# A two-block transformer kernel on one core: which expert weights are asked for before the experts begin, where they are put, and in which order

## Chip, core and metric

One core of one Trainium2 chip runs the whole program. The metric is the device time of one execution in microseconds (us), as the median of several runs. Engines are named as in the profile: PE is the matrix engine, PEld its weight load, DVE, ACT and POOL the vector, scalar and general engines, SP the engine whose queue issues nearly all DMAs here.

## What is computed

256 tokens of width 1024, all in f32. A first block of two hybrid layers (a gated recurrence and a sparse attention), then a second block: a mixer with a chunked recurrence and a "fox" attention, and a mixture of 64 experts, of which each token takes two. The change touches the second block only. Cut to what matters:

```python
y_mix = jnp.concatenate([y_rw.astype(x.dtype), y_fox.astype(x.dtype)], axis=-1)
x = x + y_mix @ w_out[l]
h = rms_norm_2(x, norm_ffn_w[l])
...
g_logits = (xt @ rg_w + rg_b).astype(jnp.float32)
g_sel = jnp.argmax(g_logits, axis=-1)
top_p, top_i = lax.top_k(jax.nn.softmax(e_logits, axis=-1), TOP_K)
...
hid = jax.nn.silu(xblk @ w_gate[e]) * (xblk @ w_up[e])
return hid @ w_down[e]
...
y = jnp.sum(yb[dest].reshape(M, TOP_K, D_) * gates[..., None].astype(yb.dtype), axis=1)
```

An expert has three matrices, gate and up (1024x512) and down (512x1024), 2 MB (2,097,152 bytes) each. All 64 are read, so 192 such loads, 402.7 MB, pass through the DMA queue of SP.

## The kernel before

The program has three parts, one after the other on the same engines: `layers_part` (the first block), `mixer_part` and `experts_part`.

**Rooms.** `mem["slots"]` holds six slots of 2 MB; `mem["region"]` is a work region whose first three slots and one more slot-sized room (at `EXTRA`, called the lone room here) take expert weights once the mixer no longer needs them. `expert_slots` (L2234) makes three buffers each for gate, up and down of them; expert e uses buffer e % 3. Only one load goes to the lone room, that of expert 0's up weights.

**The mixer's end.** On PE the recurrence ends with `chunk_products` (L1810: the products of the chunks that make up the states, first for chunks 0 and 1, then for chunk 2), the reading of states and writes (L1832 to L1864), and the output product with `w_out_2` (`out_fox` L1905 with the attention's rows, `out_rwkv` L1909 with the recurrence's). Then come the router's logits (L1935) and the choice of experts on DVE (L2628 to L2700).

**Early expert loads.** `load_first_experts` (L2242) issues the first loads; SP's block of the mixer (L1213) asks for each when its room is free: gate 0 after the mixer's last projection, up 3 after the first chunk products (`chunk_made` 1), up 0 when three of the four `y_added` are made, down 0, gate 1 and gate 2 after `y_made`, up 2 after both `y_transposed`, up 1 and down 1 after the output products, and down 2 at the start of the experts. That is ten loads. SP executes its waits and issues in this order, so one wait holds back all that stand behind it.

**The experts.** PE takes the experts in order. `step` (L2557) of expert e does gate(e) and up(e) (`into_hidden`, 64 matmuls each on L2522), down(e-1) (L2535), the gates and the combination (L2543, L2552); in the first four experts it also gathers the sorted tokens (`gather_sorted`, L2512). SP's `rest_of_pass` (L2344) asks for the rest: gate 3 in two halves of 1 MB, when PE has done half and all of gate 0, then in a loop gate e after gate e-3 was used (L2332), up e after up e-3 (L2337), down e-1 after down e-4 (L2342). The semaphore counts in the calls say "used": `load_gate(e, e - 2, b)` waits for e-2 gates done, those of experts 0 to e-3. The last expert's down weights come in two halves.

Of the kernel before, what the change touches and what calls it, by code (L numbers as in the profile page):

```python
# [23 lines left out]
P = 128  # L24
T = 256
# [151 lines left out]
def layers_part(nc, ctx, a, mem, psum, const):  # L177
# [51 lines left out]
        yb_ready yb_transposed ybt_ready out_done x_added dve_step pool_step first_ss first_step first_rstd zeroed""".split()  # L229
# [39 lines left out]
    with nc.Block() as block:  # L269

        @block.sync
        def _(sp):
# [5 lines left out]
            def load_kw(l):  # L278
# [4 lines left out]
                    .then_inc(mem["br_loaded"], 16)  # L283

            def load_w1(l):
                for v, name in enumerate(("cmp_w1_k", "cmp_w1_v")):
                    sp.dma_start(w1_c[:, v], a[name][l].rearrange("(l p) h -> p l h", p=P)).then_inc(mem["w1_loaded"][v], 16)

            def load_small(l):

                sp.dma_start(gain[:, 0], shape(a["q_norm_g"][l:l + 1], P, HD)).then_inc(mem["small_in"], 16)
                sp.dma_start(gain[:, 1:3], shape(a["k_norm_g"][l:l + 1, 1:3], P, 2, HD)).then_inc(mem["small_in"], 16)
                sp.dma_start(gain_c, shape(a["k_norm_g"][l:l + 1, 0], P, HD)).then_inc(mem["small_in"], 16)
                for v, n in enumerate(("cmp_w2_k", "cmp_w2_v")):
                    sp.dma_start(w2[:, v], a[n][l]).then_inc(mem["small_in"], 16)
                for v, n in enumerate(("rg_wr", "rg_wi")):
                    for u in range(2):
                        r = slice(64 * u, 64 * u + 64)
                        sp.dma_start(wri[r, v, :, r], a[n][l].rearrange("(i u) c d -> u c i d", u=2)[u]).then_inc(mem["small_in"], 16)

            def load_tokens(m):
                sp.dma_start(X[:, m * D:(m + 1) * D], a["x"][0, m * P:(m + 1) * P]).then_inc(mem["x_in"][m], 16)

            load_tokens(0)
            sp.dma_start(mem["const"][:, :], a["constants"][:, 0:mem["const"].shape[1]]).then_inc(mem["const_in"], 16)
            load_tokens(1)
            sp.dma_start(norm_g, a["norm_g"].rearrange("l (p c) -> p l c", c=KC)).then_inc(mem["norm_in"], 16)
            w_query = win[0, :, COL_Q:COL_KC].rearrange("(p c) n -> p c n", c=KC)
            sp.dma_start(chunk(Q_S, 512)[:, 0:KC // 2], w_query[:, 0:KC // 2]).then_inc(mem["query_half_in"], 16)
            sp.dma_start(chunk(Q_S, 512)[:, KC // 2:], w_query[:, KC // 2:]).then_inc(loaded[Q_S], 16)  # L310
            for l in range(DEPTH):
                at = l * NROWS
                sp.dma_start(rows[at + ROW_CONV:at + ROW_CB], a["conv_w"][l].rearrange("k (i p) -> (k i) p", p=P)).then_inc(mem["rows_in"], 16)
                for r, n in ((ROW_CB, "conv_b"), (ROW_BR, "rg_br"), (ROW_BI, "rg_bi"), (ROW_LAM, "rg_lambda")):
                    sp.dma_start(rows[at + r:at + r + 4], a[n][l].rearrange("(i p) -> i p", p=P)).then_inc(mem["rows_in"], 16)
                for r, n in ((ROW_PEK, "cmp_pe_k"), (ROW_PEV, "cmp_pe_v")):
                    sp.dma_start(rows[at + r:at + r + LP], a[n][l].rearrange("(l t) d -> l (t d)", t=2)).then_inc(mem["rows_in"], 16)
# [36 lines left out]
        def _(pool):  # L354
# [6 lines left out]
            pool.wait_ge(mem["const_in"], 16)  # L361
# [25 lines left out]
        def _(act):  # L387
# [4 lines left out]
            for m in range(MT):  # L392
                act.wait_ge(mem["x_in"][m], 16)
# [133 lines left out]
        def _(pe):  # L527
            pe.wait_ge(mem["const_in"], 16)
# [10 lines left out]
            for l in range(DEPTH):  # L539
# [30 lines left out]
                if l == 0:  # L570
                    for c in range(KC):
                        if c % 4 == 0:
                            pe.wait_ge(S["ht_ready"], c // 4 + 1)
                            pe.wait_ge(mem["query_half_in"] if c == 0 else loaded[Q_S], 16)
# [5 lines left out]
                if l == 0:  # L580
                    query(1)
                    pe.wait_ge(mem["rows_in"], 16 * 7 * DEPTH)
# [15 lines left out]
                pe.wait_ge(mem["br_loaded"], weights)  # L598
# [17 lines left out]
                for i in range(CT):  # L616
                    if i == 2:
                        pe.wait_ge(S["z_ready"], was("z_ready") + 1)
                        pe.wait_ge(S["qk_copied"], was("qk_copied") + 12)
                        pe.wait_ge(mem["w1_loaded"][0], weights)  # L620
# [81 lines left out]
                pe.wait_ge(mem["w1_loaded"][1], weights)  # L702
# [7 lines left out]
                pe.wait_ge(mem["small_in"], weights * 9)  # L710
# [100 lines left out]
        def _(dve):  # L811
            dve.wait_ge(S["zeroed"], 5)
            for m in range(MT):
                dve.wait_ge(mem["x_in"][m], 16)
# [20 lines left out]
            dve.wait_ge(mem["norm_in"], 16)  # L835
            for m in range(MT):
                take_features(0, m)
            for l in range(DEPTH):
                was, lam, params = before(l), lam_both[:, :, l], params_both[:, l]
                dve.wait_ge(mem["small_in"], (l + 1) * 16 * 9)  # L840
# [235 lines left out]
def mixer_part(nc, ctx, block, a, mem, psum, layout, first, second):  # L1076
# [49 lines left out]
    am, wu = room45(MT, NH, P), room45(MT, 2, NH, HD)  # L1126
    solve_in = room45(2, MT, NH, CHUNK)
# [1711 lines left out]
```

## Time and profile before

| what | value |
|---|---|
| time, median of 3 runs | 1422.87 us |
| the three runs | 1422.43, 1422.87, 1426.5 us |
| the profiled execution: span from first to last instruction | 1421.1 us (its own time is not listed beside it; the two lower runs lie 1.3 and 1.8 us above this span) |
| busy share of the span: PE, DVE, ACT, POOL | 75%, 24%, 15%, 5% |
| DMA: moved, mean | 463.37 MB, 326 GB/s |
| share of the chain of waits that ended last: DMA, PE | 54%, 21% |

How to read it: the page cuts the span into 40 slices of 35.5 us. In the first 12 the first block and the mixer compute, and the DMA engines are busy only in part; from the 15th on they move some 430 GB/s without a break, and PE, though busy for most of the time, waits in every expert for weights. The chain of waits goes back from the last instruction; it runs through DMA from the end to 592 us, and through the engines before that.

### The profile page before, as it was taken

How to read it: one execution, taken by the hardware profiler on the slowest of the kernel's cores; microseconds unless marked ns; L12 is line 12 of the kernel's file. 1: busy time of each engine (PE TensorE's matmuls, PEld its weight loads, DVE VectorE, ACT ScalarE, POOL GpSimd, SP SyncE). 2: the span in 40 equal slices, each digit the busy share in tenths (PEclk: the TensorE clock that was granted, in tenths of full speed). 3: DMA queues.
4: the chain of work that ended last, by engine and by line, in shares of the span. 5: the costliest groups of instructions: out<-in, count | busy, mean ns of one | idle time of the engine just before them, and what ended most of it. 6: DMA issues, size and time to landing. Idle time of an engine off the chain costs nothing.

```text
span 1421.1 us, 34626 instructions
## 1 busy us (share of the span) xinstructions
PE 1071.9 (75%) x15426; PEld 767.1 (54%) x15426; DVE 341.4 (24%) x971; ACT 218.0 (15%) x598; POOL 65.3 (5%) x115
## 2 busy tenths in 40 slices
PE   7999999999998999765656656665655665665665
PEld 4776577646886677644444444444444444544443
DVE  2563156312673451111101111110111101011111
ACT  1172117301432112000000000000000000000001
POOL 1100010001011100000000000000000000000000
PEclk9999999999999999988888888889888889889888
DMA  8852245133130799999999999999999999999997
GB/s 286 284 169 73 92 164 192 31 134 121 63 117 4 296 370 429 428 431 429 432 429 430 431 429 431 430 431 429 431 431 430 430 431 429 430 431 430 429 429 328
DMA packets 69328, 463.37 MB, mean 326 GB/s; under 512 B 14837, under 2 KB 18326, under 8 KB 44438
## 3 DMA queue, kind: packets, MB, share of 16 engines
q1 hardware_dynamic: 65088, 459.77, 78.5%
q10 hardware_dynamic: 4182, 2.74, 0.7%
q8 instruction: 46, 0.75, 0.2%
q14 instruction: 12, 0.10, 0.0%
HBM read 461.45 MB, written 1.05 MB: 325 GB/s over the span
## 4 chain that ended last, share of the span: by engine, by line
DMA 54%; PE 21%; issue 1%; DVE 1%; ACT 0%; POOL 0%; SPq 0%; POOLq 0%; DVEq 0%
DMA weight_slots<-in_exp_w_down_dram 54%; PE bank L2535 5%; PE bank L1460 3%; PE bank L2522 2%; PE bank L1475 1%; PE bank L2512 1%; PE bank L1455 1%; PE bank L1909 1%; PE bank L1696 1%; PE bank L2552 1%; PE bank L1677 0%; PE bank L1554 0%; PE bank L1684 0%; PE bank L2498 0%; PE bank L1631 0%
## 5 line engine op out<-in xcount | busy, mean ns | idle before, releaser
L2522 PE MATMUL bank<-weight_slots,work_region 128*32 128x128 f32 x5120 | 182.0, 302 | 114.6 <-DMA weight_slots<-in_exp_w_up_dram 94.5
L2522 PEld LDWEIGHTS bank<-weight_slots,work_region 128*32 128x32 f32 x5120 | 157.1, 121 | 141.2 <-DMA weight_slots<-in_exp_w_up_dram 104.7
L2535 PE MATMUL bank<-weight_slots,work_region 128*32 128x256 f32 x1376 | 118.1, 496 | 94.3 <-DMA weight_slots<-in_exp_w_down_dram 91.0
L2522 PE MATMUL bank<-work_region 128*32 128x128 f32 x2560 | 89.1, 298 | 60.0 <-DMA work_region<-in_exp_w_up_dram 51.3
L2535 PEld LDWEIGHTS bank<-weight_slots,work_region 128*32 128x32 f32 x1376 | 59.5, 135 | 137.5 <-issue 108.4
L2522 PEld LDWEIGHTS bank<-work_region 128*32 128x32 f32 x2560 | 76.6, 119 | 73.0 <-DMA work_region<-in_exp_w_up_dram 56.4
L2446 ACT COPY work_region<-bank 128x256 f32<-128x256 f32 x64 | 23.8, 373 | 597.3 <-PE bank L2535 597.3
L2708 DVE TENSOR_SCALAR work_region<-work_region 128x128 f32<-128x128 f32 x128 | 38.5, 343 | 287.2 <-PE bank L2543 287.2
L548 PE MATMUL bank<-weight_slots,normed_features 128*128 128x512 f32 (+2 forms) x272 | 92.7, 497 | 0.0
L2719 DVE TENSOR_TENSOR work_region<-work_region,bank 128x128 f32<-128x128 f32 x64 | 23.9, 373 | 278.3 <-PE bank L2522 278.3
L2535 PE MATMUL bank<-work_region 128*32 128x256 f32 x672 | 55.8, 484 | 44.4 <-DMA work_region<-in_exp_w_down_dram 43.7
L2552 PE MATMUL bank<-work_region 32*128 32x256 f32 x1024 | 80.9, 433 | 5.4 <-ACT work_region L2446 0.5
L2716 DVE SCALAR_TENSOR_TENSOR work_region<-work_region,bank 128x128 f32<-128x128 f32 x64 | 18.4, 288 | 221.9 <-ACT work_region L2432 221.9
L548 PEld LDWEIGHTS bank<-weight_slots,normed_features 128*128 128x128 f32 x272 | 51.2, 190 | 36.1 <-issue 31.6
L2552 PEld LDWEIGHTS bank<-work_region 32*128 32x128 f32 x1024 | 51.4, 208 | 25.6 <-ACT work_region L2446 22.6
L2535 PEld LDWEIGHTS bank<-work_region 128*32 128x32 f32 x672 | 28.8, 133 | 65.1 <-issue 46.4
L2396 POOL COPY work_region<-work_region 128x256 f32 x60 | 24.1, 402 | 815.7 <-PE bank L2522 775.9
L2432 ACT ACTIVATE work_region<-bank 128x128 f32<-128x128 f32 x64 | 17.8, 278 | 208.4 <-PE bank L2522 208.4
L1460 PE MATMUL bank<-normed_features,weight_slots 128*128 128x256 f32 x224 | 49.4, 380 | 0.0
L1460 PEld LDWEIGHTS bank<-normed_features,weight_slots 128*128 128x128 f32 x224 | 42.2, 190 | 5.6
L554 PE MATMUL bank<-normed_features,weight_slots 128*128 128x256 f32 x192 | 43.5, 381 | 0.0
L554 PEld LDWEIGHTS bank<-normed_features,weight_slots 128*128 128x128 f32 x192 | 35.9, 190 | 6.0 <-issue 0.8
(441 smaller groups left out, 1212.1 us busy)
## 6 DMA issues: line engine op xcount, KB each, us to landing
weight_slots<-in_exp_w_gate_dram SPq DMA_DIRECT2D x42, 2048.0 KB, 41.5
weight_slots<-in_exp_w_up_dram SPq DMA_DIRECT2D x42, 2048.0 KB, 40.8
weight_slots<-in_exp_w_down_dram SPq DMA_DIRECT2D x42, 2048.0 KB, 40.4
work_region<-in_exp_w_up_dram SPq DMA_DIRECT2D x22, 2048.0 KB, 41.0
work_region<-in_exp_w_gate_dram SPq DMA_DIRECT2D x21, 2048.0 KB, 41.5
work_region<-in_exp_w_down_dram SPq DMA_DIRECT2D x21, 2048.0 KB, 40.5
weight_slots<-in_w_in_dram SPq DMA_DIRECT2D x15, 2048.0 KB, 11.4
weight_slots<-in_w_out_dram SPq DMA_DIRECT2D x6, 2048.0 KB, 8.0
```

What stands on the lines that cost most here:

```text
L548: mm = nc.tensor.matmul(out, ht[:, c, m * P:(m + 1) * P], w[:, c, cols], start=c == 0, stop=c == KC - 1)
L554: mm = nc.tensor.matmul(out, w[:, c, cols], ht[:, c, :], start=c == 0, stop=c == KC - 1)
L1460: mm = nc.tensor.matmul(out, w[:, c, cols], ht[:, c, :], start=c == 0, stop=c == KC - 1)
L2396: nc.gpsimd.tensor_copy(xt[b], x_sorted[:, :, bass.ds(at, BLK)]).then_inc(Q["xt_ready"], 1)
L2432: nc.scalar.activation(th, B[4][:, 0:P], ACT.Tanh, scale=0.5).then_inc(Q["gate_tanh"], 1)
L2446: nc.scalar.copy(y, B[7][:, 0:256]).then_inc(Q["y_ready"], 1)
L2522: mm = nc.tensor.matmul(B[bank][BLK * j:BLK * (j + 1), 0:P], x[:, c], w[u][:, c, j * P:(j + 1) * P], start=c == 0, stop=c == KC - 1, tile_ ...
L2535: mm = nc.tensor.matmul(B[7][BLK * j:BLK * (j + 1), 0:256], hidt[u][:, BLK * k:BLK * (k + 1)], w_down[u][:, k, j * 256:(j + 1) * 256], sta ...
L2552: mm = nc.tensor.matmul(B[j][:, m * 256:(m + 1) * 256], sgt[u][r, m], y[r], start=False, stop=True, skip_group_check=True, tile_position=( ...
L2708: ins = V.tensor_scalar(sel_gate[:, m], const("slot_of"), p, g, ALU.is_equal, ALU.mult)
L2716: V.scalar_tensor_tensor(th, th, 1.0, B[4][:, 0:P], ALU.add, ALU.mult).then_inc(Q["hid_half"], 1)
L2719: V.tensor_tensor(by_row(hid), in_order(th), in_order(B[5][:, 0:P]), ALU.mult).then_inc(Q["hid_ready"], 1)
```

## The change

Sizes and counts of the computation stay. What moves:

- **Rooms of the mixer.** Some tiles of the recurrence change places, so that up buffer 0 and down buffer 0 (slots 1 and 4) are free after the chunk products: `inverse_t` and `spare` go next to `am` and `solve_in` in slot 4, `wu` and the reads' tiles to slot 5, `state` to the place of `a_`, and the token rows `vtok` to two places that are free by then (`lora_w` and rows of `raw_flat`). `w_out_2` is loaded by row halves (the attention's 512 rows first, then the recurrence's) instead of column halves. The constants' tile keeps its first 128 columns and 512 more as a room that can be written later.
- **Which loads come early, and when.** Between gate 0 and the second chunk products no expert load is asked for. At `chunk_made` 2 up 0, down 0 and gate 1 are asked for together, then gate 2 (`g_taken` 2), gate 4 (`y_made`), up 1 (`attention_out`, a new count), up 2 (`y_transposed`), down 1 and down 2 (`out_done` 4). The lone room takes gate 1 instead of up 0, so gate buffer 1 is free for gate 4. Up 3 is no longer among them.
- **Half of gate 3** (1 MB) goes to three rooms that are free before the experts: 256 KB each to the router's weights (after the logits) and to the constants (after the normed tokens are made, `xn_made`), 512 KB to the tokens' first half (after PE has read them, `seeded`).
- **The rest of gate 3** comes in two pieces of 512 KB when PE has done a quarter and a half of gate 0, up 3 in two halves of 1 MB at the half and the end of up 0. From up 4 on the order is as before; the first round of the loop is written out.
- Ten semaphores are those of the first block and used again later; PE waits for the second half of `w_out_2` ahead of `out_rwkv`; POOL clears its padding after two gates instead of one up.

The core of the diff:

```diff
         sp.wait_ge(S["rkv_done"], 6)
         load_first_experts(sp, a, mem, (("gate", 0),))
-        sp.wait_ge(S["chunk_made"], 1)
-        load_first_experts(sp, a, mem, (("up", 3),))
-        sp.wait_ge(S["bonus_ready"], MT)
-        sp.wait_ge(S["y_added"], 3)
-        load_first_experts(sp, a, mem, (("up", 0),))
+        sp.wait_ge(S["chunk_made"], 2)
+        load_first_experts(sp, a, mem, (("up", 0), ("down", 0), ("gate", 1)))
+        sp.wait_ge(S["g_taken"], 2)
+        load_first_experts(sp, a, mem, (("gate", 2),))
         sp.wait_ge(S["y_made"], MT)
-        load_first_experts(sp, a, mem, BEHIND_UNITS)
+        load_first_experts(sp, a, mem, (("gate", 4),))
+        sp.wait_ge(S["attention_out"], 1)
+        load_first_experts(sp, a, mem, (("up", 1),))
         sp.wait_ge(S["y_transposed"], MT)
         load_first_experts(sp, a, mem, (("up", 2),))
-        for i in range(2):
-            sp.wait_ge(S["out_done"], 3 + i)
-            load_first_experts(sp, a, mem, BEHIND_OUT[i:i + 1])
+        sp.wait_ge(S["out_done"], 4)
+        load_first_experts(sp, a, mem, (("down", 1), ("down", 2)))
...
-        out_fox(0, 1)
+        out_fox(0, 1).then_inc(S["attention_out"], 1)
+        pe.wait_ge(loaded[WO2_S[1]], 16 * (DEPTH * 2 + 2))
...
-        if (name, e) == ("up", 0):
+        if (name, e) == ("gate", 1):
             dst, ready = mem["region"][:, EXTRA:EXTRA + SLOT].rearrange("p (c n) -> p c n", c=KC), mem["lone_in"]
...
-AT_EXPERTS = (("down", 2),)
+PARTS = ((2, 3), (3, 4), (0, 2))
+def gate3_rooms(mem):
+    return [view(mem["router"][:, 0:DE], 1, DE), view(mem["old_const"], 1, DE), view(mem["x"][:, 0:D], 2, DE)]
+def load_gate3_part(sp, a, mem, i):
+    first, last = PARTS[i]
+    src = a["exp_w_gate_2"][0, 3].rearrange("(p c) n -> p c n", c=KC)
+    sp.dma_start(gate3_rooms(mem)[i], src[:, first:last]).then_inc(mem["gate_parts_in"], 16)
...
-            sp.wait_ge(Q["gate_half"], 1)
-            sp.dma_start(w_gate[0][:, 0:KC // 2], src[:, 0:KC // 2]).then_inc(mem["gate_half_in"], 16)
-            sp.wait_ge(Q["gate_done"], 1)
-            sp.dma_start(w_gate[0][:, KC // 2:], src[:, KC // 2:]).then_inc(gate_in[0], 16)
-            with sp.Fori(0, ROUNDS - 1) as k:
+            for i in range(2):
+                sp.wait_ge(Q["gate_part"], i + 1)
+                sp.dma_start(w_gate[0][:, 2 * i:2 * i + 2], src[:, 4 + 2 * i:6 + 2 * i]).then_inc(mem["gate_parts_in"], 16)
+            src = into(3, "exp_w_up_2").rearrange("a (p c) n -> p (a c) n", c=KC)
+            sp.wait_ge(Q["up_half"], 1)
+            sp.dma_start(w_up[0][:, 0:KC // 2], src[:, 0:KC // 2]).then_inc(mem["up_half_in"], 16)
+            sp.wait_ge(Q["up_done"], 1)
+            sp.dma_start(w_up[0][:, KC // 2:], src[:, KC // 2:]).then_inc(up_in[0], 16)
+            for e in range(4, 4 + NBUF):
+                if e > 4:
+                    load_gate(e, e - 2, e % NBUF)
+                load_up(e, e - 2, e % NBUF)
+                load_down(e - 1, e - 3, (e - 1) % NBUF)
+            with sp.Fori(1, ROUNDS - 1) as k:
...
         sp.sem_inc(Q["tokens_free"], 1)
-        load_first_experts(sp, a, mem, AT_EXPERTS)
+        sp.wait_ge(mem["logits_made"], 1)
+        load_gate3_part(sp, a, mem, 0)
+        sp.wait_ge(mem["xn_made"], MT)
+        load_gate3_part(sp, a, mem, 1)
+        sp.wait_ge(S["seeded"], 1)
+        load_gate3_part(sp, a, mem, 2)
         rest_of_pass()
...
+            if first and e == 1:
+                pe.wait_ge(mem["lone_in"], 16)
+            elif first and e == 3:
+                pe.wait_ge(mem["gate_parts_in"], 16 * (len(PARTS) + 2))
```

How the instructions move, on SP's queue at the mixer's end (names: `exp_w_gate`, `exp_w_up`, `exp_w_down` are the three matrices; a row is one issue, with its destination and source and the columns per partition, 4096 being 2 MB). Before:

```order
L1221 DMA weight_slots<-in_w_out_dram 128x8x512 x2
L2251 DMA weight_slots<-in_exp_w_gate_dram 128x4096
L2251 DMA weight_slots<-in_exp_w_up_dram 128x4096
L2251 DMA work_region<-in_exp_w_up_dram 128x4096
L2251 DMA weight_slots<-in_exp_w_down_dram 128x4096
L2251 DMA weight_slots<-in_exp_w_gate_dram 128x4096
L2251 DMA work_region<-in_exp_w_gate_dram 128x4096
L2251 DMA work_region<-in_exp_w_up_dram 128x4096
L2251 DMA weight_slots<-in_exp_w_up_dram 128x4096
L2251 DMA weight_slots<-in_exp_w_down_dram 128x4096
```

The same stretch in the changed kernel:

```order
L1224 DMA weight_slots<-in_w_out_dram 128x4x1024 x2
L2258 DMA weight_slots<-in_exp_w_gate_dram 128x4096
L2258 DMA weight_slots<-in_exp_w_up_dram 128x4096
L2258 DMA weight_slots<-in_exp_w_down_dram 128x4096
L2258 DMA work_region<-in_exp_w_gate_dram 128x4096 x2
L2258 DMA weight_slots<-in_exp_w_gate_dram 128x4096
L2258 DMA weight_slots<-in_exp_w_up_dram 128x4096
L2258 DMA work_region<-in_exp_w_up_dram 128x4096
L2258 DMA weight_slots<-in_exp_w_down_dram 128x4096
L2258 DMA work_region<-in_exp_w_down_dram 128x4096
```

In both, ten loads come before the router; before, the second is up 3 and the tenth (down 2) stands in the experts' part.

On SP's queue at the start of the experts. Before:

```order
L2251 DMA work_region<-in_exp_w_down_dram 128x4096
L2347 DMA weight_slots<-in_exp_w_gate_dram 128x2048
L2349 DMA weight_slots<-in_exp_w_gate_dram 128x2048
...
L2332 DMA weight_slots<-in_exp_w_gate_dram 128x4096
L2337 DMA weight_slots<-in_exp_w_up_dram 128x4096
```

The same stretch in the changed kernel:

```order
L2274 DMA router_weights<-in_exp_w_gate_dram 128x512
L2274 DMA const_rows<-in_exp_w_gate_dram 128x512
L2274 DMA tokens<-in_exp_w_gate_dram 128x1024
L2365 DMA weight_slots<-in_exp_w_gate_dram 128x1024 x2
L2368 DMA weight_slots<-in_exp_w_up_dram 128x2048
L2370 DMA weight_slots<-in_exp_w_up_dram 128x2048
L2354 DMA weight_slots<-in_exp_w_up_dram 128x4096
```

Gate 3 is now five pieces, three of them ahead of the experts, and up 3 takes the place of gate 4 behind them.

On PE, expert 3's gate product. Before it is 64 matmuls from one slot, together with up:

```order
L2522 MATMUL bank<-weight_slots,tokens 32x128 x64
```

In the changed kernel it reads its chunks from the three rooms and the slot, in the same count:

```order
L2556 MATMUL bank<-tokens 32x128 x8
L2556 MATMUL bank<-router_weights,tokens 32x128 x4
L2556 MATMUL bank<-const_rows,tokens 32x128 x4
L2556 MATMUL bank<-weight_slots,tokens 32x128 x48
```

Apart from the places of tiles, PE, DVE, ACT and POOL have the same matmuls, copies and element-wise operations, in the same order.

## Rows read from the trace of the kernel before

**Rows 1.** The page: what the DMA engines moved in 40 slices of the span.

```profile
GB/s 286 284 169 73 92 164 192 31 134 121 63 117 4 296 370 429 428 431 429 432 429 430 431 429 431 430 431 429 431 431 430 430 431 429 430 431 430 429 429 328
```

**Rows 2.** The chain that ended last, in order of time: start us, us, what.

```profile
484.68 3.44 PE bank L1905 x8
...
512.33 0.43 PE bank L2488 x2
...
573.57 2.00 issue
...
592.10 40.34 DMA weight_slots<-in_exp_w_down_dram
...
1381.26 31.83 DMA weight_slots<-in_exp_w_down_dram
```

**Rows 3.** Windows: each engine's busy time, PE clock, DMA share, GB/s moved.

```profile
468.00:518.00 50.00, 45.97 (x500) 32.16 (x495) 29.61 (x80) 7.83 (x19) 6.70 (x10) 1.00 0.94 379
518.00:538.50 20.50, 19.78 (x467) 16.54 (x469) 6.65 (x21) 3.70 (x9) 0.32 (x1) 1.00 0.88 346
538.50:566.50 28.00, 25.13 (x412) 19.92 (x408) 3.35 (x11) 5.51 (x12) 1.20 (x3) 1.00 1.01 429
...
600.00:1380.00 780.00, 482.51 (x9483) 341.11 (x9479) 84.12 (x267) 53.35 (x159) 21.95 (x55) 0.85 1.01 430
...
484.00:516.00 32.00, 29.82 (x132) 19.16 (x133) 17.95 (x50) 5.11 (x13) 4.25 (x7) 1.00 1.00 428
```

**Rows 4.** Timeline of SP's queue, 340 to 620 us: start us, us, issue.

```profile
468.66 0.34 SPq L2251 DMA_DIRECT2D weight_slots<-in_exp_w_up_dram  x1
...
479.97 0.33 SPq L2251 DMA_DIRECT2D weight_slots<-in_exp_w_down_dram  x1
...
502.76 0.36 SPq L2251 DMA_DIRECT2D work_region<-in_exp_w_down_dram  x1
519.77 0.33 SPq L2347 DMA_DIRECT2D weight_slots<-in_exp_w_gate_dram  x1
520.64 0.56 SPq L2349 DMA_DIRECT2D weight_slots<-in_exp_w_gate_dram  x1
...
526.74 0.34 SPq L2337 DMA_DIRECT2D weight_slots<-in_exp_w_up_dram  x1
529.55 0.33 SPq L2342 DMA_DIRECT2D weight_slots<-in_exp_w_down_dram  x1
536.72 0.33 SPq L2332 DMA_DIRECT2D work_region<-in_exp_w_gate_dram  x1
...
564.57 0.33 SPq L2332 DMA_DIRECT2D weight_slots<-in_exp_w_gate_dram  x1
```

**Rows 5.** Windows of 1 us at the start of the experts, same columns.

```profile
520.00:521.00 1.00, 1.00 (x48) 1.00 (x40) 1.00 (x3) 0.28 (x1) 0.00 (x0) 1.00 0.64 90
521.00:522.00 1.00, 1.00 (x48) 1.00 (x40) 0.62 (x3) 0.00 (x0) 0.00 (x0) 1.00 0.68 188
522.00:523.00 1.00, 0.71 (x17) 0.31 (x9) 0.49 (x2) 0.26 (x1) 0.32 (x1) 1.00 0.86 352
523.00:524.00 1.00, 1.00 (x37) 1.00 (x41) 0.68 (x3) 0.11 (x1) 0.00 (x0) 1.00 1.02 418
524.00:525.00 1.00, 1.00 (x48) 1.00 (x42) 0.00 (x0) 0.00 (x0) 0.00 (x0) 1.00 1.03 434
```

**Rows 6.** Timeline of PE: start us, us, line, operation, count.

```profile
470.71 0.22 PE L1823 MATMUL bank<-work_region 64*64 64x64 f32 x1
...
518.63 1.95 PE L2522 MATMUL bank<-weight_slots,tokens 128*32 128x128 f32 x64
520.40 1.93 PE L2522 MATMUL bank<-work_region,tokens 128*32 128x128 f32 x64
```

**Rows 7.** DMA issues by line: count, KB each, median us to landing.

```profile
weight_slots<-in_exp_w_gate_dram SPq DMA_DIRECT2D x2, 1024.0 KB, 6.2
...
weight_slots<-in_w_in_dram SPq DMA_DIRECT2D x1, 256.0 KB, 3.2
```

More of the change, by code:

```diff
@@ L1588, in _ @@
         weigh(5)
-        w_out = [slot[:, s, :].rearrange("p (k n) -> p k n", k=KC) for s in WO2_S]
+        w_attention, w_recurrent = [view(slot[:, s, :], CT, D) for s in WO2_S]
+        columns = [slice(h * 512, (h + 1) * 512) for h in range(2)]
         made = [0]
@@ L2382, in _ @@
                 load_first_experts(sp, a, mem, ALL_FIRST)
+                for i in range(len(PARTS)):
+                    load_gate3_part(sp, a, mem, i)
                 rest_of_pass()
@@ L2482, in seed @@
                 tokens = X[:, m * D + j * 256:m * D + (j + 1) * 256]
-                nc.tensor.matmul(B[j][:, m * 256:(m + 1) * 256], ident, tokens, start=m == 1, stop=False, skip_group_check=True)
+                mm = nc.tensor.matmul(B[j][:, m * 256:(m + 1) * 256], ident, tokens, start=m == 1, stop=False, skip_group_check=True)
+            return mm
         seed(1, range(4))
-        seed(0, range(4))
+        seed(0, range(4)).then_inc(S["seeded"], 1)
         pe.wait_ge(S["member_ready"], 1)
@@ L2514, in gather_sorted, with into_hidden, chunks_of, gate3_chunks @@
                 mm.then_inc(Q["sorted_made"], 1)
-        def into_hidden(x, u, bank, w, done, halves=False):
-            for c in range(KC):
-                if halves and c % 4 == 0:
+        def into_hidden(x, bank, chunks, done, first_rows=False, parts=None, every=0):
+            for c, w in enumerate(chunks):
+                if first_rows and c % 4 == 0:
                     pe.wait_ge(Q["rows_taken"], c // 4 + 1)
                 for j in range(4):
-                    mm = nc.tensor.matmul(B[bank][BLK * j:BLK * (j + 1), 0:P], x[:, c], w[u][:, c, j * P:(j + 1) * P],
+                    mm = nc.tensor.matmul(B[bank][BLK * j:BLK * (j + 1), 0:P], x[:, c], w[:, j * P:(j + 1) * P],
                                           start=c == 0, stop=c == KC - 1, tile_position=(0, BLK * j))
-                if halves and c == KC // 2 - 1:
-                    mm.then_inc(Q["gate_half"], 1)
+                if parts and (c + 1) % every == 0 and c < KC // 2:
+                    mm.then_inc(parts, 1)
             mm.then_inc(done, 1)
+        def chunks_of(w):
+            return [w[:, c] for c in range(KC)]
+        def gate3_chunks():
+            rooms, chunks = gate3_rooms(mem), [None] * KC
+            for (first, last), weights in zip(PARTS, rooms):
+                for c in range(first, last):
+                    chunks[c] = weights[:, c - first]
+            for c in range(4, KC):
+                chunks[c] = w_gate[0][:, c - 4]
+            return chunks
         def down(e, u, use, last=False):
@@ L2793, in program @@
         }
[L2794 removed]
+        mem["const"], mem["old_const"] = mem["all_const"][:, 0:first], mem["all_const"][:, P:P + DE]
+        assert layout["ident"] == (0, P) and first <= P + DE
+        for n in ("rows2_in", "router_in", "route_ready", "logits_made", "gate_parts_in", "up_half_in", "xn_made"):
             mem[n] = sem(n)
```

166 lines of the change are left out of this document (83 added, 83 removed).

## The prediction

> **What bounds it now.** I read first what the DMA engines moved by slices [rows 1]: from the 15th slice to the last but one about 430 GB/s without a break. The chain that ended last says the same: from 592 us to the last half of the last down weights it goes through weight loads alone, and that half ends at 1381.26 + 31.83 = 1413.1 us [rows 2]. Then the long window: 430 GB/s from 600 to 1380 us [rows 3]. One load of 2.097 MB is therefore worth 2.097 MB / 430 GB/s = 4.88 us, and the end of the kernel is decided by one count: **how many of the 191 loads behind gate 0 are through by the time the stream no longer breaks off.** A load more is 4.88 us less at the end, whatever the engines do meanwhile.
>
> So I looked at where the stream still breaks off. SP asks for the first load behind gate 0 at 468.66 us and for the ninth at 502.76 [rows 4]. In the 50 us from 468 to 518 the engines move 379 GB/s, 18.95 MB, just these nine loads [rows 3]. Then they fall idle, 90 GB/s at 520 us [rows 5], because the next request, half of gate 3, waits for PE to use half of gate 0 and goes out at 519.77 [rows 4]. From 520 to 523 us 90, 188 and 352 GB/s come instead of 430: (340 + 242 + 78)/430 = 1.5 us are missing, so a request moves at full rate from 521.5 us, **1.8 us after it is issued**, when nothing lies ahead of it. In 518 to 538.5 us they move 346 GB/s, 7.09 MB. From 538.5 us on there is no hole: 429 and then 430 GB/s [rows 3].
>
> I therefore count at 538.5 us. Before: (18.95 + 7.09)/2.097 = 12.42 loads; the window also holds instruction fetches, and packets still in flight at its end, so I take 12.36.
>
> **The change, part by part.**
>
> *Places of tiles, semaphores, `w_out_2` by rows.* The same operations in the same order on PE, DVE, ACT and POOL; taken at 0. The second half of `w_out_2`, for which PE now waits by itself, is asked for ahead of gate 0, as before, so it has long landed. POOL's later padding is covered by its next wait, for the sorted tokens, which come long after. What this can cost or gain is a shift of PE's own times; the largest stall of PE without a releaser near this place is 2.0 us [rows 2], so I bound it by 2.0 us either way and take 0.
>
> *The first requests.* They move from 468.66 us to the end of the second chunk products. PE's last matmul of those ends at 470.71 + 0.22 = 470.93 [rows 6], so the three loads go out at 471.0 to 471.8, 2.3 us later than the first did. They move at full rate from 471.0 + 1.8 = 472.8 us. In return nothing breaks off between them: before, the third request came only at 479.97, 11.3 us after the first [rows 4], which is the time of 2.3 loads with two asked for. The next ones are in time: gate 4 goes out where down 0 did, at 479.97; up 1 when the second of the attention's products ends, 484.68 + 3.44 = 488.1 [rows 2], and up 2, down 1 and down 2 by 502.76 as before. By then the queue has moved (502.8 - 472.8)/4.9 = 6.1 loads of the seven asked for, so it is never empty.
>
> *The extra megabyte.* The three parts of gate 3 wait for the logits, the normed tokens and PE's seeding matmuls. All are over when PE counts the members, at 512.33 [rows 2], and the queue is busy until after 517, so they cost no wait. At 428 GB/s (4.90 us a load) [rows 3] nine and a half loads take 46.6 us: 472.8 + 46.6 = **519.4 us**. Up to the next step, at 521.1, that leaves a reserve of 1.7 us, should three requests at once start up more slowly than one.
>
> *Behind the experts' start.* PE does 64 matmuls of gate 0 from 518.63 and 64 of up 0 from 520.40 [rows 6]; the half of gate 0 was signalled at 519.77 [rows 4], so a quarter comes at 519.3, half of up 0 at about 521.5 and its end at 522.4. The requests move 1.8 us later: gate 3's quarters at 521.1 and 522.3, through at 523.5; up 3's halves ready at 523.3 and 524.2, through at 528.4. From here PE's times bind: up 4 is asked for at 526.74 and moves at 528.5, through at 533.4; down 3, asked for at 529.55, is through at 538.3; gate 5 is asked for at 536.72 and cannot move before **538.5 us** [rows 4]. What stands ahead of it is all that was asked for: 13 loads. The hole around 520 shrinks to 1.7 us, and two gaps of 0.1 and 0.2 remain.
>
> *The sum.* At 538.5 us 13 loads instead of 12.36: 0.64 x 4.88 = 3.1 us. The lead lasts if the queue stays filled. The next request that comes late is the 20th, at 564.57 [rows 4], with 19 ahead of it. By 566.4 the stream has moved 13 + 27.9 us x 429 GB/s = 13 + 5.7 = 18.7 loads, so 0.3 loads, 1.4 us, are left. After that PE runs ahead and requests pile up. The weights arrive in time for PE: gate 3 by 523.5 and up 3 by 528.4, while PE ends expert 2's gate, which releases gate 5's request, only at 536.7 [rows 4] and comes to expert 3 after that. The span becomes 1421.1 - 3.1 = 1418.0. The profiled execution's own time is its span and the 1.3 to 1.8 us around it; against the median of 1422.87 the forecast is **1419.8 us**.
>
> *The pieces.* Expert 3's gate and up come in seven pieces of 256 KB to 1 MB instead of three. Their price in the stream is not shown for 256 KB. Below: the two halves of 1 MB asked for 0.9 us apart pass at 418 and 434 GB/s across their border [rows 5], so a piece behind another costs nothing. Above: alone, 1 MB took 6.2 us to land and 256 KB 3.2 [rows 7], against 2.44 and 0.61 at full rate, so 2.6 to 3.8 us apiece when none overlaps. I take 0, as the nearest row is the queued pair. The Trainium skill ("DMA: Bandwidth & Descriptors", Bandwidth) has a rule against this: batch DMAs to at least 1 MiB, since smaller ones lose much of the peak. By that rule the sum would be the slower rival's below, 1430.3 us; the queued halves do not show it.
>
> **The rivals.**
>
> *Faster: the hole closes altogether.* If PE reaches its experts 1 to 2 us sooner, or a request moves faster than 1.8 us after its issue, the supply no longer binds and the stream runs on from 472.8 us: (538.5 - 472.8)/4.9 = 13.4 loads, 1.0 more than before, 5.1 us: 1417.8 us. For it: the extra megabyte leaves only 1.7 us to close. Against it: gate 5's request hangs on PE's third gate, whose work does not change.
>
> *Same: the gain shrinks on the way.* If the three requests at once start slowly, or PE meets a code stall of 2.0 us [rows 2] at the experts' start, now that the queue is busy there, every us beyond the reserve is lost at the end: 3.1 - 2.0 = 1.1 us gained, 1421.8 us. For it: the one stall of that size fell under a full queue. Against it: the reserve, and that the times of PE ahead of the experts rest on PE and DVE.
>
> *Slower: the pieces are serial.* If each of the seven pieces pays its start of 1.8 us on an empty queue, they take, from 472.8 + 9 x 4.9 = 516.9 us (nine loads through), 2 loads x 4.88 + 7 x 1.8 = 22.4 us, and 11 loads are through at 539.3. Before, 12.36 + 0.8/4.88 = 12.52 were through by then: 1.52 loads behind, 7.4 us, and the time is 1430.3 us. It decides from the point where a piece costs more than it saves: 11 loads were through before at 538.5 - 1.36 x 4.88 = 531.9 us, so from (531.9 - 516.9 - 9.8)/7 = 0.7 us a piece on the kernel is slower. For it: the landing times of small loads [rows 7]. Against it: the queued halves [rows 5], and that the first three pieces queue behind whole loads. It is where the Trainium skill's rule on small DMAs ("DMA: Bandwidth & Descriptors", Bandwidth) would lead.
>
> *The change doesn't do what it says:* requests stay where they were because SP's queue is held by an earlier wait. Then 1422.9. Against it: each wait in the new order ends before the queue runs empty, as worked out above.
>
> **How the numbers follow.** The forecast with its own spread (1418.7 to 1421.0) has 0.60. The smaller gain, with the case of no change, 0.20, up to 1422.9. The closed hole 0.14, serial pieces 0.06. The range of 8 in 10 runs from the closed hole to the lost gain: 1417.6 to 1422.9. A measurement of this kernel tells about 0.3% from no change, 4.3 us, so faster means below 1418.6 and slower above 1427.1. Faster: the closed hole and a little of the forecast's edge, 0.17. Slower: the serial pieces and what I have not seen, 0.07. Same: 0.76.
>
> **What would show it.** Right: requests at 471 us in a row; about 428 GB/s from 474 to 519 us without a break; a hole of under 2 us at 520; 13 loads moved by 538.5 us; 430 GB/s from there, and the last half of the down weights landing near 1410.0 us. Wrong in a step: dips between the pieces at 520 to 528 us (serial pieces), PE's first gate later than 518.6 us (a shift of PE), no hole at all (closed). The forecast is wrong if the last landing moves by less than 1 or more than 5 us.

## The result and the profile after

| what | before | after |
|---|---|---|
| median, 19 runs each | 1423.91 us | 1429.46 us |
| lowest to highest | 1422.43 to 1428.66 | 1427.23 to 1433.24 |
| ratio, 95% interval | | 1.0038 (1.0030 to 1.0046) |
| profiled execution: span | 1421.1 us | 1426.5 us |
| the same, own time | not listed | 1428.55 us |

The kernel became slower, by 5.5 us; 1419.8 was forecast, so the miss is 9.7 us. The profile is read in the order of the prediction. First SP's queue: start us, us, issue.

```profile
470.63 0.34 SPq L2258 DMA_DIRECT2D weight_slots<-in_exp_w_up_dram  x1
471.01 0.43 SPq L2258 DMA_DIRECT2D weight_slots<-in_exp_w_down_dram  x1
471.49 1.24 SPq L2258 DMA_DIRECT2D work_region<-in_exp_w_gate_dram  x2
...
512.69 0.33 SPq L2274 DMA_DIRECT2D tokens<-in_exp_w_gate_dram  x1
522.23 2.00 SPq L2365 DMA_DIRECT2D weight_slots<-in_exp_w_gate_dram  x2
...
529.64 0.33 SPq L2354 DMA_DIRECT2D weight_slots<-in_exp_w_up_dram  x1
533.40 0.33 SPq L2359 DMA_DIRECT2D weight_slots<-in_exp_w_down_dram  x1
540.58 0.33 SPq L2349 DMA_DIRECT2D work_region<-in_exp_w_gate_dram  x1
```

The first requests go out where they were forecast (471.0 to 471.8). Everything that hangs on PE's experts is 3 to 4 us late: the quarters go out at 522.2 us, where the prediction had worked out 519.3, and gate 5 at 540.58 instead of 536.72 [rows 4]. Then the windows of after (stretch, its length in us, PE's busy time and instructions, PE's clock as a share of full speed, DMA share, GB/s). The first repeats the prediction's count of loads at 538.5 us, but at the time at which gate 5's request moves here, 1.8 us after its issue.

```profile
468.00:542.40 74.40, 68.08 (x948) 0.95 0.90 367
468.00:600.00 132.00, 119.21 (x1986) 0.97 0.95 391
...
542.50:544.50 2.00, 1.88 (x33) 1.00 0.86 320
```

And before, the same two:

```profile
468.00:538.50 70.50, 65.75 (x964) 1.00 0.92 369
468.00:600.00 132.00, 119.03 (x2052) 1.00 0.96 397
```

When gate 5's request begins to move, 27.3 MB are through, 13.02 loads, against 12.40 at that point before: 0.62 load ahead, 0.64 was forecast. But that point comes at 542.4 us and not at 538.5. At 600 us after is **behind**, by 6 GB/s x 132 us = 0.8 MB = 0.38 load, 1.8 us. So the gain came and was eaten by PE's lateness. PE's timeline of after shows where it is late (start us, us, line, operation, count, idle before and what ended it):

```profile
478.43 0.68 PE L1845 MATMUL bank<-weight_slots 64*64 64x64 f32 x28 [2.14 <-issue]
...
516.16 5.44 PE L2532 MATMUL bank<-normed_features,normed_tokens 128*128 128x128 f32 x32 [1.23 <-DVE normed_features L2711]
521.53 3.70 PE L2556 MATMUL bank<-weight_slots,tokens 128*32 128x128 f32 x128
...
532.73 0.63 PE L2581 MATMUL bank<-weight_slots,work_region 128*32 128x256 f32 x5 [1.46 <-issue]
```

The same three places before:

```profile
477.66 0.68 PE L1841 MATMUL bank<-work_region,weight_slots 64*64 64x64 f32 x28 [1.04 <-issue]
514.89 3.81 PE L2498 MATMUL bank<-normed_features,normed_tokens 128*128 128x128 f32 x32 [1.23 <-DVE normed_features L2661]
528.74 0.63 PE L2535 MATMUL bank<-weight_slots,work_region 128*32 128x256 f32 x4 [0.33 <-issue]
```

Two waits for "issue", which means that the profile shows nothing that PE waited for, have grown by 1.1 us each, and the same 32 matmuls ahead of the first gate take 5.44 us instead of 3.81. The windows show PE's clock there (same columns):

```profile
476.00:478.00 2.00, 0.29 (x18) 1.00 1.04 434
478.00:480.00 2.00, 1.42 (x42) 0.77 1.01 434
480.00:482.00 2.00, 2.00 (x25) 0.50 0.99 426
...
518.00:520.00 2.00, 2.00 (x12) 0.50 0.79 306
```

```profile
600.00:1380.00 780.00, 479.15 (x9514) 0.86 1.01 428
```

The chain of waits of after shows it more sharply, in the starts of the down products that wait for the same buffer, three experts or nine loads apart (start us, us, what):

```profile
971.96 1.97 PE bank L2581 x32
...
1016.02 1.97 PE bank L2581 x32
...
1060.07 3.27 PE bank L2581 x32
```

Nine loads take 44.05 us, 4.894 a load. In the chain of before:

```profile
983.61 2.74 PE bank L2535 x32
...
1027.47 1.97 PE bank L2535 x32
...
1071.35 1.97 PE bank L2535 x32
```

There it is 43.87, 4.874 a load (4.875 over the whole stretch). From 600 to 1380 us the difference is 0.62 load, 3.0 us, which the prediction did not have at all.

**The account of the two profiles:** 0.62 load gained by 542.4 us, -3.0; PE later at gate 5, +3.9; the queue runs thin at 542.5 to 544.5 us (320 GB/s), +0.5; the slower stream up to 600 us, +0.4, and from there, +3.0; what is left, +0.6, falls at the end, where PE does the last but one down product at half clock (3.64 us for 32 matmuls, 2.70 before). The sum is 5.4 us, the difference of the spans.

### The profile page after: what moved, and what is told of

It is laid out like the page before. It is cut to its first block, busy times and chain, and to the rows that moved or that the text cites. A ratio compares the mean times of both kernels' runs of the same rounds, so it can differ in the third digit from the quotient of the medians.

```text
span 1426.5 us, 34632 instructions
## 1 busy us (share of the span) xinstructions
PE 1073.0 (75%) x15426; PEld 770.7 (54%) x15426; DVE 341.7 (24%) x971; ACT 217.8 (15%) x598; POOL 65.1 (5%) x115
## 4 chain that ended last, share of the span: by engine, by line
DMA 54%; PE 21%; issue 1%; DVE 1%; ACT 0%; POOL 0%; POOLq 0%; DVEq 0%
DMA work_region<-in_exp_w_down_dram 54%; PE bank L2581 5%; PE bank L1463 3%; PE bank L2556 2%; PE bank L1478 1%; PE bank L2546 1%; PE bank L1458 1%; PE bank L1914 1%; PE bank L2598 1%; PE bank L1700 1%; PE bank L1909 1%; PE bank L2532 0%; PE bank L1557 0%; PE bank L1688 0%; PE bank L1681 0%
## 5 line engine op out<-in xcount | busy, mean ns | idle before, releaser
L2581 PE MATMUL bank<-weight_slots,work_region 128*32 128x256 f32 x1376 | 112.9, 479 | 88.0 <-DMA weight_slots<-in_exp_w_down_dram 83.4
L2556 PE MATMUL bank<-work_region 128*32 128x128 f32 x2560 | 93.3, 307 | 58.0 <-DMA work_region<-in_exp_w_up_dram 50.1
L2556 PEld LDWEIGHTS bank<-work_region 128*32 128x32 f32 x2560 | 80.6, 124 | 71.1 <-DMA work_region<-in_exp_w_up_dram 54.9
L2581 PEld LDWEIGHTS bank<-work_region 128*32 128x32 f32 x672 | 29.8, 136 | 68.6 <-issue 52.3
```

The source lines that it names most:

```text
L2556: mm = nc.tensor.matmul(B[bank][BLK * j:BLK * (j + 1), 0:P], x[:, c], w[:, j * P:(j + 1) * P], start=c == 0, stop=c == KC - 1, tile_positi ...
L2581: mm = nc.tensor.matmul(B[7][BLK * j:BLK * (j + 1), 0:256], hidt[u][:, BLK * k:BLK * (k + 1)], w_down[u][:, k, j * 256:(j + 1) * 256], sta ...
```

## Experiments

Two questions were open: what slows PE, and what slows the stream. Places are given in bytes of a partition, counted from the first byte of the slots in the kernels without padding; where that byte itself lies the profile does not show, so the multiples in the expectations are counted from there too. "Us a load" is the spacing of the landings between 600 and 1380 us, from the trace's DMA records, good to some 0.002. Each experiment has its own profile. Where a time is marked "one", it is that of a single run.

### Both kernels again

No edit.

> The kernel before, unchanged, profiled a second time. Theory A (the slower stream belongs to the changed kernel): 600 to 1380 us again at 430 GB/s, a load each 4.875 us, first gate at 518.6, gate 5 asked for at 536.7 within 0.5 us. Rival B (rate and start vary from run to run whatever the kernel): the rate lies anywhere between 428 and 431 GB/s, or the first gate moves by over 1 us. In either case the time is within 0.1% of before.

> The changed kernel, unchanged, profiled a second time. Theory A: 428.5 GB/s from 600 to 1380 us again, 0.62 load behind by 1380; PE's clock falls to half ahead of the experts' first gate again, first gate at 521.5 and gate 5 asked for at 540.6. Rival B: 430 GB/s, or PE's clock stays whole and the first gate comes at 520 and gate 5 before 539. Time 1427 to 1432.

Measured: 1424.98 (ratio 1.0006, 0.9995 to 1.0016) and 1429.17 us (1.0034, 1.0022 to 1.0045). The rates stayed with the kernels on one chip: 4.875 and 4.896 us a load. PE's start did not: in the second profile of before the requests come 1.6 to 1.9 us later (first at 470.25, gate 5 at 538.61) and the span is 1424.3 us. So a single profile places PE to within some 2 us only. In the second profile of after, the stall ahead of 480 us is 2.69 us and the clock is at 0.50 behind it; at 518 us, where theory A wanted the half clock, it is whole, and gate 5 is asked for at 542.90 all the same. Theory A holds for the rate; for PE the lateness came again, and the half clock in one of the two places.

### What slows the stream: places

e3, before, the only change a wider tile ahead of the region:

```diff
-            "const": sbuf("const_rows", first),
+            "const": sbuf("const_rows", P + DE)[:, 0:first],
```

> The kernel before with the constants' tile 36 columns wider, so that the work region lies 144 bytes higher, as in the changed kernel, and nothing else changed. If the place of the region in memory slows the stream: 428.5 GB/s from 600 to 1380 and some 3 us more, 1426 to 1427. If not: 430 GB/s and 1423.9 as before.

Measured: 1427.51 us (1.0023, 1.0013 to 1.0033), 4.894 us a load. **Moving the region, and the tiles behind it, by 144 bytes, with the same instructions in the same order, gives the changed kernel's rate**, and 3.3 us. In the windows of this run (same columns), as in after:

```profile
600.00:1380.00 780.00, 479.03 (x9458) 0.85 1.01 428
```

e4, the changed kernel with the region 112 bytes higher, gave no time, since it does not fit: its last tensor needs 256 bytes and 248 are left. e5 gives the region the same place within 256 bytes as in before in another way:

```diff
+            "router": sbuf("router_weights", (KC + 1) * (NGROUP + NE))[:, :],
+            "norm_g2": sbuf("mixer_norm_gain", KC)[:, :],
...
             "region": sbuf("work_region", REGION)[:, :],
-            "router": sbuf("router_weights", (KC + 1) * (NGROUP + NE))[:, :],
```

> The changed kernel with the router's weights and four small tiles ahead of the work region instead of behind it, so that the region begins 112 bytes past a multiple of 256, as in the kernel before (there 125296 bytes from the start of each partition, in the changed kernel 125440, here 128112). Theory A (the region's place slowed the stream): a load each 4.875 us instead of 4.894, 430 GB/s from 600 to 1380 us, and 1429.2 - 3.0 = 1426.2 us. Rival C (the widened constants act in another way): still 4.894 us and 1429.

Measured: 1431.08 us (1.004, 1.0027 to 1.0053), 4.896 us a load. The region's place within 256 bytes does not decide by itself.

e6 and e18, before with padding ahead of everything:

```diff
+            "pad": sbuf("padding", 28),
             "slots": sbuf("weight_slots", ...
```

> The kernel before with 112 bytes of padding ahead of the six weight slots, so that all nine buffers lie off a multiple of 256 bytes, the six slots by 112 and the region by 224. Packets took 611.0 ns in some stretches of before and 614.5 in others. If being off the multiple is what makes packets fast: 611 ns throughout, 4.863 us a load instead of 4.875, 191 x 0.012 = 2.3 us less, 1421.9. If what counts is only that slots and region differ: as before, 4.875 us and 1424.2.

> The kernel before with 112 bytes of padding ahead of the slots, a second time. If its gain was the stream's: 611.0 ns, 4.864 us a load, 1421.4 and 0.9975 of before again, with the upper end of the interval below 1. If it was chance: 1423.5.

Measured: 1421.39 (0.9974, 0.9959 to 0.9989) and 1422.29 us (0.9987, 0.9978 to 0.9995); 4.864 and 4.862 us a load. The windows of e6:

```profile
600.00:1380.00 780.00, 481.21 (x9479) 0.85 1.01 431
```

This is the one version that beats both kernels, by 2.9 and 1.4 us against before, and it does nothing but move tiles. All but four of the 20,533 packets of 16 KB in the stretch take 611 ns in it; in before two thirds do (mean 612.5), in after and e3 a fifth (614.7).

In before the packets also show where the rate changes. Put to their loads in the order of the queue, those into the region take 611.0 ns and those into the slots 613.1 in the mean, up to 614.7; the profiles of e1 and e12 have the same split. So within one run the rate changes with the room that is written.

The other places, each by one number, in before (e12, e14, e16, e17) and in the changed kernel (e9 to e11 by padding of 12, 16 and 24 columns, e15 and e19 with the constants behind the region):

> The changed kernel with 48 bytes of padding ahead of the weight slots, so that all nine buffers lie 48 bytes past a multiple of 64, as the slots do in the kernel before with 112 bytes of padding. If a place off the multiples of 64 for the six slots is what lets every packet take 611 ns: 4.864 us a load instead of 4.895, 191 x 0.031 = 5.9 us less than the changed kernel, 1423.4. If the padding of 112 bytes was a single lucky place: 4.895 us and 1429.3.

> The same with 64 bytes, so that all nine buffers lie on multiples of 64. If what counts is being off the multiple of 64: 614.7 ns a packet and 4.895 us a load, as in the changed kernel. If it is being off 512: 611 ns and 4.864.

> The same with 96 bytes, 32 past a multiple of 64. If any place off 64 will do: 611 ns. If only 48 past it does: 614.7.

> The kernel before with the work region 16 bytes higher, on a multiple of 64 and 128, the slots where they were. If the region's place off the multiple of 64 is what gave two thirds of the packets of before 611 ns: 614.7 throughout. If what counts is on which side of some larger step the tiles lie: as before, 612.5 on average.

> The kernel before with the region 112 bytes higher and the slots where they were. If the region's place alone decides: 611 ns for every packet and 4.864 us a load, as with padding ahead of the slots. If the slots' place decides: as before, 612.5 ns on average; if any shift of the region against the slots beyond some bytes is slow: 614.7.

> The changed kernel with the constants' tile behind the work region instead of ahead of it, so that the region begins at 122880 bytes, 2560 lower. If the stream is slow because the region lies above some address near 125440: below 614.7 ns a packet and below 4.895 us a load. If the changed kernel is slow for a reason of its own: 614.7 and 4.895.

> The kernel before with 48 bytes ahead of the weight slots, slots and region moved together. If the distance between slots and region (125296 bytes) and a start off a multiple of 64 decide: 611.0 ns a packet and 4.864 us a load, as with 112 bytes. If 112 bytes is a single lucky place: 612.5 to 614.7 ns.

> The same with 64 bytes. If the distance between slots and region decides alone: 612.5 ns as in before or better. If a start off the multiple of 64 is needed as well: 612.5 and not 611.0.

| kernel | slots at | region at | us a load | time, us |
|---|---|---|---|---|
| before | 0 | 125296 | 4.875 | 1423.9 |
| e12 | 0 | 125312 | 4.875 | 1425.4 (one) |
| e14 | 0 | 125408 | 4.895 | 1428.6 (one) |
| e3 | 0 | 125440 | 4.894 | 1427.5 |
| e16 | 48 | 125344 | 4.894 | 1427.6 (one) |
| e17 | 64 | 125360 | 4.894 | 1428.9 (one) |
| e6, e18 | 112 | 125408 | 4.864, 4.862 | 1421.4, 1422.3 |
| changed | 0 | 125440 | 4.895 | 1429.5 |
| e5 | 0 | 128112 | 4.896 | 1431.1 |
| e15, e19 | 0 | 122880 | 4.895, 4.894 | 1424.9 (one), 1429.2 |
| e9 | 48 | 125488 | 4.895 | 1429.8 |
| e10 | 64 | 125504 | 4.895 | 1432.0 (one) |
| e11 | 96 | 125536 | 4.904 | 1428.1 (one) |

Each rule that I tried fell. The region's place alone does not decide: at 125408 its own loads are slow with the slots at 0 (e14, 614.8 ns a packet) and fast with them at 112 (e6, 611.0). The distance from slots to region does not: 125296 is fast at 112 and slow at 48 and 64. Being off a multiple of 64 does not (e9 against e6). What is shown is that the rate belongs to the places, the same in each profile of the same places, and that four rates occur: 4.863, 4.875, 4.895 and 4.904. Each edit also moves the tiles behind the one it names, so which of them count is not taken apart. Why stays open.

The Trainium skill ("DMA: Bandwidth & Descriptors", How a descriptor splits into AXI transactions) says that a descriptor that starts off a multiple of 256 bytes costs extra beats. It does not tell the fast places from the slow ones here: in e6 the slots lie 112 and the region 224 bytes past a multiple of 256, counted from the first byte, so wherever that byte lies at most one of the two is aligned, and both take 611.0 ns. What the extra beats cost no run here shows.

### What slows PE: the loads in front of its code

e8, the changed kernel with the first loads late:

```diff
         sp.wait_ge(S["chunk_made"], 2)
-        load_first_experts(sp, a, mem, (("up", 0), ("down", 0), ("gate", 1)))
         sp.wait_ge(S["g_taken"], 2)
-        load_first_experts(sp, a, mem, (("gate", 2),))
         sp.wait_ge(S["y_made"], MT)
+        load_first_experts(sp, a, mem, (("up", 0), ("down", 0), ("gate", 1)))
+        load_first_experts(sp, a, mem, (("gate", 2),))
         load_first_experts(sp, a, mem, (("gate", 4),))
```

> The changed kernel with up 0, down 0, gate 1 and gate 2 asked for only when the recurrence's reads are made (about 480 us instead of 471). Theory A (the fetches of PE's code come late behind the loads): the stall ahead of the states' last products shrinks from 2.1 to 2.7 us to 1.0 to 1.4, PE's clock stays whole there, and PE gains 1.2 us or more between 450 and 485; the stream loses 8 to 9 us of start and the time is 5 to 8 us more. Rival E (the stall has nothing to do with the loads): 2.1 us or more again.

Measured: 1432.86 us, one time, 3.4 above the changed kernel where 5 to 8 were expected. The stall is gone altogether, PE goes from the reads straight on, and the clock stays whole. In the windows of e8 (same columns):

```profile
476.00:478.00 2.00, 1.61 (x85) 1.00 0.03 8
478.00:480.00 2.00, 0.70 (x24) 1.00 0.00 0
480.00:482.00 2.00, 1.82 (x19) 1.00 0.68 123
```

The 8 GB/s from 476 to 478 us are one packet of 16 KB on a queue of its own (q8, "instruction" in the profile). The one ahead of it, which counts for the place of the stall, starts at 474.22. That these are PE's code is read from their times: from the start of such a packet to PE's going on it takes 2.2 to 2.4 us in all 19 profiles with a stall here, of either order. What differs is its start, measured against the matmul 48 ahead of the stall: -0.25 to 0.14 us in the nine profiles of before's order, with one load just through or almost; 0.82 to 1.74 us in the ten of the changed order; -1.8 with no load asked for (e8). So **behind the early loads the fetch of PE's next code block starts later, PE stands still, and in most profiles its clock falls behind the stall.**

How late PE is in all can be read over the profiles, each from the same matmul of the recurrence (L1631 in before, L1635 in after, at 449 to 454 us) to the same one of the output product (L1905, L1909), and from there to expert 2's gate, on which gate 5's request hangs:

| profiles | to the output product | from there to expert 2's gate | both |
|---|---|---|---|
| order of before, 9 profiles | 29.9 to 30.4 | 53.2 to 55.6 | 83.3 to 85.5, median 83.5 |
| changed order, 10 profiles (without e8) | 30.5 to 34.2 | 53.2 to 59.7 | 84.5 to 93.9, median 88.4 |
| e8 | 29.95 | 55.25 | 85.2 |

PE reaches the place of gate 5's request 4.9 us later in the median, more than the 3.1 us that were to be gained. By the medians of the parts 3.5 us come up in the first and 1.6 in the second, by the stall ahead of down(0)'s last matmuls (0.28 to 1.37 us in before's order, 0.64 to 2.83 in the changed one) and by half clocks. Not all of the first part is the stall's: e7, e10, e13 and e19 stand at half clock for 3.4 us between 455 and 462 us, before any early load is asked for, and are 1.2 to 1.6 us late by that. From the matmul 48 ahead of the stall on, the medians are 8.5 against 6.0 us, so the stall and the clock behind it cost 2.5; e8, with 6.0, gives these back in full, but it keeps the second part's lateness. What makes the second stall longer was not taken apart, and no run took PE's lateness away without giving up early loads, so its price in the time is counted and not measured.

e13, only one of the first loads early:

```diff
-        load_first_experts(sp, a, mem, (("up", 0), ("down", 0), ("gate", 1)))
+        load_first_experts(sp, a, mem, (("up", 0),))
         sp.wait_ge(S["g_taken"], 2)
+        sp.wait_ge(S["y_added"], 3)
+        load_first_experts(sp, a, mem, (("down", 0), ("gate", 1)))
```

> The changed kernel with up 0 alone asked for at the second chunk products, and down 0, gate 1 and gate 2 when three of the four reads are added, some 4 us later, just before up 0 is through. If the depth of the queue delays the fetch of PE's code: the stall shrinks from 2.1 to 3.0 us to 1.0 to 1.4, PE's clock stays whole, the stream has no gap, and the time falls by 1.3 to 3 us from 1429.3, to 1427. If any load under way is enough: stall 2.1 us or more, 1429.3 within 0.5.

Measured: 1429.48 us (1.0036, 1.0021 to 1.0052), stall 2.14 us, clock 0.50 at 482 us. The rival is nearer: with one load under way, and the next three asked for at 476.0 to 477.3 us, the code's packet starts at 477.08, and nothing is given back. A single load with none behind it was not tried.

e7, the early megabyte taken back:

```diff
-        sp.wait_ge(mem["logits_made"], 1)
-        load_gate3_part(sp, a, mem, 0)
...
+            if behind_quarters:
+                behind_quarters()
```

> The changed kernel without the early megabyte: the three parts of gate 3 go out behind the two quarters. Theory A (the queue runs empty only 0.5 us at gate 5's request, so early loads still count): half a load, 2.4 us, less what that gap gives back, so 1.9 us more than the changed kernel, 1431. Rival D (PE's lateness alone decides, and the early megabyte was worth nothing): within 0.5 us of the changed kernel, 1429.

Measured: 1432.59 us (1.0044, 1.0031 to 1.0057), 468 to 600 us at 375 GB/s. That is 1.5 us above e5 on the same chip and 3.1 above the changed kernel's median (by the ratios to before 0.0006, or 0.9 us), and the stream up to 600 us is slower than in both profiles of after (386 and 391 GB/s). It speaks for A, the megabyte still counts with PE late; the intervals of the times overlap, so the times alone do not settle it.

e19 repeats e15, whose single run was the fastest of all with the changed order, with 403 GB/s from 468 to 600 us, a stall of 2.14 us, and a whole clock behind it:

> The changed kernel with the constants' tile behind the work region, a second time and timed. If the whole clock of the one look belongs to these places: 1425 again, 0.9975 of the changed kernel or 1.001 of before, and a profile with a whole clock at 480 us. If it was the single run: about 1429, 1.0035 of before.

Measured: 1429.21 us (1.004, 1.0026 to 1.0054), the clock at 0.50 at 480 us. The fast time belonged to the single run. e15's profile, where gate 5 is asked for at 536.85 us as in before, hints at what the order would give with PE on time: 403 against 397 GB/s (392 in the second profile of before) over 132 us are 0.8 MB, 0.38 load, 1.8 us ahead of before at 600 us, in spite of the slow stream.

## Why the prediction was wrong

- *"Places of tiles ... the same operations in the same order ... taken at 0."* **This step failed.** It asked only what the operations do, and bounded the places by a shift of PE. They set the rate of the weight stream: 4.894 instead of 4.875 us a load, 3.3 us by e3. That is the larger part of the 5.5 us that the kernel lost, and a third of the 9.7 us by which the forecast missed. The sum's "430 GB/s from there" failed with it, since that rate was carried over from before as if no place of a tile could move it.
- *PE's own times, "I bound it by 2.0 us either way and take 0".* **Failed as well, and by the count it is the larger part of the miss.** The rival "the gain shrinks" named the mechanism, a code stall behind a full queue, but put it at the experts' start and bounded it by 2.0 us. It sits first at 476 us, where before at most one load was under way [rows 4], and costs 2.5 us in the median with the clock behind it; in all PE is 4.9 us later at gate 5, where 0 was taken. The sign that the prediction gave for a shift of PE, a first gate later than 518.6 us, came at 521.53. The rival's reason against, "the times of PE ahead of the experts rest on PE and DVE", is what was wrong: they rest on the code's arrival too, and the clock, which the prediction left out, was half there in eight of ten profiles.
- *The first requests, the extra megabyte and the count.* Right: requests at 470.6 to 472.7, 428 GB/s from 474 us to 516, and 13.02 loads when gate 5's request moves, though that is 3.9 us later than forecast. The gain in the count was 0.62 load, 0.64 was forecast.
- *The hole at 520 us.* Forecast to shrink to 1.7 us; counted as in [rows 5] 3.4 us are missing from 520 to 524 (45, 0, 16 and 201 GB/s), because the first gate came 2.9 us later.
- *"Gate 5's request hangs on PE's third gate, whose work does not change."* The work did not, its time did. This is how all of PE's lateness gets into the count.
- *The slower rival, serial pieces (1430.3).* The time came out near it, its reason did not. In the median a packet of 2 KB took 84 ns, of 4 KB 159, of 8 KB 309, of 16 KB 611, which over 16 engines is 390, 412, 424 and 429 GB/s. While the first three pieces pass, from 516 to 519 us, before the queue runs out, the windows have 344, 358 and 397 GB/s, 0.44 us short of 430 in all, where the prediction's turning point was 0.7 us for each piece. The Trainium skill's rule ("DMA: Bandwidth & Descriptors", Bandwidth) was not what cost here.
- Taken together, on one chip: places, from before to e3, 1424.2 to 1427.5, +3.3 us; order alone, from e3 to the changed kernel at the same slow stream, 1427.5 to 1429.2, +1.7, where the intervals of the two ratios overlap, so that what is shown is that the forecast gain of 3.1 is absent, and not that the order alone loses.

## What to carry to other kernels

Where a kernel is bound by one long stream, measure its time per load again after every change of the tiles' places, and take it from the changed kernel; 112 bytes of padding gained 2.9 and 1.4 us here, and the reordering gained nothing. A request that is moved ahead of PE's dense code can also move ahead of the fetch of that code: look for waits for "issue" in the stretch in which the queue was empty until now, and price them by those under a full queue. And since PE after a wait of 2 to 3 us went on at half clock in eight of ten profiles, what hangs on it at the end of the stretch is the thing to count, not the requests that come early.

## What was not expected of the hardware

- The rate of a stream of 16 KB packets depends on where the tiles lie: 611.0, 612.5, 614.7 or 615.7 ns a packet in the mean, 4.86 to 4.90 us a load. All but the last came again on other chips.
- A fetch of 16 KB of PE's code starts 0.7 to 2.0 us later with weight loads in the middle of their passage than at the end of one. PE stood for 2.1 to 3.0 us, against 1.0 to 1.3 in before's order and no wait in e8, with no load under way. The Trainium skill ("Runtime: NRT & Kernel Launch", Instruction fetch mechanics) describes the refill in 16 KB blocks by a queue of the engine's own and calls its cost mostly hidden. The blocks and the queue are in the trace; for these 64x64 matmuls under load the cost is not hidden, and the measurement decides.
- After a stall of 2.1 to 3.0 us PE's granted clock was 0.50 (1.2 GHz) in eight of ten profiles of the changed order, and whole in two with stalls of 2.14 and 2.69 us (e15, e11). With stalls of 1.0 to 1.3 us it stayed whole there in all nine of before's order. At the experts' start, from 513 to 523 us, the half clock came in seven of the ten and in one of the nine (e3), so there it is not the change's alone.
